# The high halves of a weight group at two places of ScalarE's queue

**Profiler page.** One profiled execution on the slowest core, in us unless ns is written; L12 is line 12 of the kernel. 1 busy time (PEld: TensorE's weight loads), 2 busy tenths in 40 slices (PEclk: granted clock), 3 DMA queues, 4 the chain that ended last, 5 costly groups with the idle time before them and its releaser, 6 DMA issues. The chain is left out here.

```text
span 662.4 us, 10348 instructions
## 1 busy us (share of the span) xinstructions
PE 636.5 (96%) x3700; PEld 521.5 (79%) x3700; DVE 392.7 (59%) x986; ACT 355.8 (54%) x818; POOL 241.4 (36%) x209
## 2 busy tenths in 40 slices
PE   6999999999999999999999999999999999999996
PEld 4977887777778767679998897777777876776996
DVE  4322775986868558640381249679787765764124
ACT  4522734585465586862353454456655648678121
POOL 1443343345043781023416433343424359300330
PEclk9999999998999999999999999999999999999999
DMA  8447967553452403212372587644535222130202
GB/s 261 127 138 227 269 206 230 194 160 89 97 140 72 139 1 116 76 28 101 98 223 64 171 261 228 173 137 118 169 84 128 77 82 79 64 128 1 96 33 96
DMA packets 78589, 85.78 MB, mean 129 GB/s; under 512 B 21013, under 2 KB 62229, under 8 KB 78537
## 3 DMA queue, kind: packets, MB, share of 16 engines
q1 hardware_dynamic: 78537, 85.11, 42.9%
HBM read 70.38 MB, written 13.94 MB: 127 GB/s over the span
## 5 line engine op out<-in xcount | busy, mean ns | idle before, releaser
L727 POOL TENSOR_TENSOR w_low<-w_raw,w_high 128x512 fp32r<-128x512 f32 (+2 forms) x156 | 198.9, 1306 | 346.2 <-ACT w_high L769 346.1
L1343 PE MATMUL bank<-uT,w_high 128*128 128x512 f32 x400 | 160.4, 401 | 1.7 <-DVE cqlow L1145 0.9
L1345 PE MATMUL bank<-uT,w_low 128*128 128x512 f32 x400 | 158.6, 397 | 0.0
L1344 PE MATMUL bank<-uT,w_high 128*128 128x512 f32 x400 | 158.3, 396 | 0.0
L882 ACT ACTIVATE probs<-probs,negmax 128x128 f32<-128x128 f32 (+3 forms) x160 | 88.7, 558 | 53.9 <-DVE negmax L1187 52.9
L769 ACT ACTIVATE w_high<-w_raw 128x1024 fp32r<-128x1024 f32 (+2 forms) x78 | 76.4, 1030 | 27.6 <-DMA w_raw<-in_w_out 24.3
L1343 PEld LDWEIGHTS bank<-uT,w_high 128*128 128x128 f32 x400 | 75.8, 189 | 19.6 <-issue 3.3
L1345 PEld LDWEIGHTS bank<-uT,w_low 128*128 128x128 f32 x400 | 75.4, 189 | 17.8
L1344 PEld LDWEIGHTS bank<-uT,w_high 128*128 128x128 f32 x400 | 75.6, 189 | 16.0
L1343 PE MATMUL bank<-w_high,mix 128*128 128x256 f32 x256 | 72.4, 283 | 0.0
L1344 PE MATMUL bank<-w_low,mix 128*128 128x256 f32 x256 | 71.8, 280 | 0.0
(11 more groups left out here) (167 smaller groups left out, 1016.8 us busy)
## 6 DMA issues: line engine op xcount, KB each, us to landing
w_raw<-in_w_in SPq DMA_DIRECT2D x27, 1024.0 KB, 5.4
w_raw<-in_w_out SPq DMA_DIRECT2D x8, 1024.0 KB, 4.8
parts_dram<-staging SPq DMA_DIRECT2D x12, 512.0 KB, 6.9
strips<-strips_dram SPq DMA_DIRECT2D x24, 256.0 KB, 4.9
dqk<-parts_dram SPq DMA_DIRECT2D x24, 256.0 KB, 4.2
hX<-in_x SPq DMA_DIRECT2D x8, 512.0 KB, 5.8
qidx<-parts_dram SPq DMA_DIRECT2D x12, 256.0 KB, 4.2
w_raw<-in_w_in SPq DMA_DIRECT2D x4, 512.0 KB, 5.7
```

What stands on the lines that cost most here:

```text
L727: ins = nc.gpsimd.tensor_tensor(w_low[:, s, ks, 0:w], w_raw[:, s, ks, 0:w], w_high[:, s, ks, 0:w].bitcast(F32), ALU.subtract)
L1343: nc.tensor.matmul(out_ap, lh, rh, start=start, stop=False)
L1344: nc.tensor.matmul(out_ap, lh, rl, start=False, stop=False)
L1345: return nc.tensor.matmul(out_ap, ll, rh, start=False, stop=stop)
```

**Timings so far.**

| what | before |
|---|---|
| median of three runs | 665.01 us (664.68 to 666.29) |
| the profiled execution's own time | 664.22 us |
| its span | 662.4 us |
| TensorE matmul busy | 636.5 us (96%) |
| VectorE busy | 392.7 us (59%) |
| ScalarE busy | 355.8 us (54%) |
| GpSimd busy | 241.4 us (36%) |
| `w_high` on ScalarE (L769) | 78 halves, 76.4 us, 1030 ns each |
| `w_low` on GpSimd (L727) | 156 instructions, 198.9 us, 1306 ns each |

**Reference program.**

```python
for layer in range(DEPTH):
    u = rms_norm(h, norm_pre[layer])
    proj = u @ w_in[layer]
    ...
    y_a = mla_branch(...) * jax.nn.silu(a_g)
    y_b = dilated_branch(b_q, b_k, b_v, bias_b) * jax.nn.silu(b_g)
    y_c = sparse_branch(c_q, c_k, c_v, c_qi, c_ki, c_wi, bias_c, k_top) * jax.nn.silu(c_g)
    y_d = diff_branch(...) * jax.nn.silu(d_g)
    y = jnp.concatenate([y_a, y_b, y_c, y_d], axis=-1) @ w_out[layer]
    h = h + rms_norm(y, norm_post[layer])
```

**Change tried.**

`second_halves` gives each group from the fourth on (number 3 to 18 of the layer) a later step, the next `unit`, `lead` or `pv` in the list, if there is one. At the old step ScalarE makes only the first half of `w_high`; the second half is made at the later step. Queue order on the other engines is unchanged. A `lead` has no work of its own on ScalarE, so where the later step follows directly as a `lead`, ScalarE's queue stays as it was. For group 13 (`bv`) the old step is `unit cqq 1`, the new one for the second half is `pv 1`, with `scores 5 0 2` and `turn 4 0` in between. For group 17 they are `pv 3` and `lead ga 1`, with `scores 10 0 1` and `aweights` in between.

```diff
+def second_halves():
+
+    at = {}
+    for s, groups in CONVERT_AT.items():
+        for g in groups:
+            if 3 <= g < NGI + 3 and s in STEPS:
+                later = [t for t in STEPS[STEPS.index(s) + 1:] if t[0] in ("unit", "lead", "pv")]
+                if later:
+                    at.setdefault(later[0], []).append(g)
+    return at
+
+
+SECOND_HALF_AT = second_halves()
+PARTED = [g for groups in SECOND_HALF_AT.values() for g in groups]
...
-            def high(g):
+            def high(g, halves=(0, 1)):
                 if g >= DEPTH * NG:
                     return
                 wait_w_loaded(act, g)
                 w = WIDTH[g % NG]
-                for half in range(2):
+                for half in halves:
...
                 if kind not in ("y01", "y"):
+                    for g in SECOND_HALF_AT.get(step, ()):
+                        high(l * NG + g, (1,))
                     for g in CONVERT_AT.get(step, ()):
-                        high(l * NG + g)
+                        high(l * NG + g, (0,) if g in PARTED else (0, 1))
```

**Effect.** The edit cost 0.95% of the run time.

The kernel after took 670.0 us (median of 11 runs, 665.69 to 674.67), the kernel before beside it 664.68 us (11 runs, 661.61 to 666.73). The ratio is 1.0095, with a 95% interval from 1.0073 to 1.0116: slower by 6.3 us by the ratio (the medians lie 5.3 us apart). The profiled execution of the kernel after has a span of 669.4 us (its own time 671.17 us), 7.0 us more than that of before. TensorE is busy for 637.2 us (before 636.5), ScalarE for 355.9 us (before 355.8), VectorE for 392.8 us (before 392.7): no work was added, so the loss is in waits and in TensorE's granted clock (the share of its full speed that the chip lets it run at).

What follows compares the result with a forecast made beforehand. The prediction took TensorE to bound the kernel (busy 636.5 of 662.4 us). It summed 665.0 + 2.0 (`dsq` delayed) - 0.4 (branch A's weights freed) = 666.6 us, range 664.5 to 668.8.

Steps and rivals of the forecast that it cites:

- TensorE bounds the kernel: Whole kernel: TensorE busy 636.5 of 662.4 us, never waiting for `w_low`; conversions count only through what follows in ScalarE's queue.
- a risk on the slower side: First product of `bq`: a late second half could make TensorE wait for `w_low`; no size given.
- The second half of `bv` delays `dsq`: ScalarE between a transposed copy and `dsq`: `dsq` and `ckk` shift 1.0 us, once a layer, 2.0 us in all.
- The second half of `w_out`'s second group: ScalarE ahead of branch A's weights: 1.0 us leaves the way, giving back 0.2 us a layer, 0.4 us in all.
- The rival: TensorE's gaps behind ScalarE (2.9 us over eight waits) go, `dsq`'s delay is absorbed: near 663.5 us; no separate chance given.
- The sum: Whole kernel: 665.0 us plus 2.0 us for `dsq` minus 0.4 us at branch A, 666.6 us.

**Why the prediction was wrong.**

The forecast was 666.6 us, with a range from 664.5 to 668.8; measured were 670.0 us, against 664.68 us for the kernel before.

**The main cause of the slower time is that two of the moved second halves came too late: that of the weight group `bq`, for GpSimd and through it for TensorE, which is the larger part in the profile, and that of `bv`, which stood ahead of `dsq` (the squares of branch D's output).** In ScalarE's queue the second half of `bq`'s high part fell behind two transposed copies and six exponentials and started 4.1 us later in layer 0. GpSimd stood idle for 2.54 us between its two pairs of `w_low` (the rest that GpSimd writes), and TensorE, which before had found `w_low` ready with 0.09 us to spare in layer 0 and 2.22 us in layer 1, waited 2.69 us and 0.64 us. In the profile TensorE fell back by 5.3 us at these two places (1.5 us of it through its clock) and by 1.9 us at the two uses of `dsq`, and the whole span was 7.0 us longer. With only `bq` moved the kernel took 670.52 us against 665.5 (ratio 1.0077, 1.0053 to 1.0101); with its half moved behind a single instruction (0.5 us) it took 664.8 us (0.9999, 0.9977 to 1.0022). With only `bv` moved it took 669.29 us (1.0060, 1.0037 to 1.0082), so by the times alone the two cannot be ranked. With both left whole and all others moved it took 666.17 us against 665.56 (1.0002, 0.9986 to 1.0018).

**TensorE bounds the kernel, none of its waits is for `w_low`, and so a conversion counts only through what stands behind it in ScalarE's queue.** TensorE does bound the kernel; the conclusion about the conversions is the step that failed. A wait that is absent from a profile says that the slack is not negative, not how large it is. The slack was in the trace: GpSimd's last `w_low` of `bq` ended at 128.78, and TensorE's first product of `bq` started at 128.87. The late half of `bq` was named as a risk on the slower side, but it had no term in the sum; a subtraction of those two times would have shown that it needs one. Moving a half by 4.1 us, with 1.6 us of it hidden behind GpSimd's first pair (which ran until 126.44 in the profile after, and would have had the second half by 124.8), leaves 2.5 us of idle GpSimd, and with 0.09 us of slack nearly all of that is TensorE's.

**The second half of `bv` delays `dsq` by 1.0 us, once and not twice, in each layer: 2.0 us.** The mechanism was right: TensorE waited 0.96 us for `dsq` in each layer, and the wait for `ckk` behind it stayed at 0.38 us. The price in time was too small. With only `bv` moved the kernel was 3.8 us slower at the median (669.29 against 665.5), where the two waits are 1.9 us. Its mean granted clock was 0.9908 over nine executions against 0.9937 over 27, and by an estimate from these (0.0029 of 665 us) that is worth the other 1.9 us. In two profiled executions TensorE fell to half its clock for 3.4 us, starting 2.3 to 2.7 us behind the end of this wait. The Trainium skill, in "TensorE: Matmul & The Clock Gate", section "What's actually happening", has the gate follow how busy TensorE has been lately, with a half and a full setting only; the rows at 0.50 and 1.00 agree.

**The second half of `w_out`'s second group leaves the way of branch A's weights and gives back 0.2 us a layer.** It did: the wait of 0.29 us at the spread of branch A is gone in both layers. A like cost on the other side was missed: the second half of `w_out`'s first group now holds up a transposed copy, and TensorE waits 0.44 us for it in each layer. The two about cancel.

**The rival: halves that let other work pass take away gaps behind ScalarE, and the kernel ends at 663.5 us.** They took none away but that 0.29 us: the waits for transposed copies rose from 2.9 to 3.8 us.

**The sum** had 2.0 us for `dsq` and 0.4 us given back. In the profile TensorE lost 2.9 us at the first use of `bq` in layer 0, 1.5 us to the clock right behind it, 0.9 us at the same place in layer 1, and 0.9 and 1.0 us for `dsq`; the copies and branch A come out at about nothing. That is 7.2 us, and TensorE was 0.2 us ahead when the first of these came: 7.0 us. The clock had no term in the forecast. In this pair of profiles it happens to be even over the whole span (0.993 in both, as before has a stretch at half clock at 80.3 us that after has not), but the kernels in which `bq` or `bv` was held up had means from 0.990 to 0.992 over their executions, and the two in which neither was had 0.994 and 0.995, as the kernel before had 0.993 and 0.994 beside them.

**What to carry to other kernels.**

When work is moved later in an engine's queue, look up the last reader in the trace and subtract: the end of the last producer from the start of the first consumer. An absent wait stood for 0.09 us of slack in layer 0 here and for 2.22 us at the same place in layer 1. A helper chain with a stage in between (here ScalarE, GpSimd, TensorE) could be fed in halves here without a measured loss (0.9999, 0.9977 to 1.0022) when the second half arrived before the middle stage had used up the first. And a stall of TensorE can be worth more than its length: two waits of 0.96 us went with 4.0 us of time (2.5 to 5.5) and a lower mean clock.

**What the runs showed of the hardware.**

A stall of TensorE under 3 us was followed by half clock in one execution (2.69 us, then 0.50 of full speed for 3.2 us, 1.5 us lost) and not in another (2.74 us, then full speed). So was a gap of 0.97 us with eight matmuls of two columns each and another gap of 0.39 us behind it: half clock after it in both layers of the profile with `bq` and `bv` moved (and in layer 1 of the one with all but `bq` moved), full clock in both layers of the profiles with only `bv` and with all groups moved. A wait of 1.0 us near 79 us was followed by half clock in the profile before and by full clock in the one after, so such stretches belong to the kernel before as well. What decides between them no run here shows. The clock does show in the spread: the eleven executions of the kernel after had mean granted clocks from 0.987 to 0.996 and the one at 0.987 took 674.67 us, the fastest of the three at 0.996 took 665.69 us.

The time of the load of `w_raw` for `bq` in layer 0 differed from execution to execution: the first half of the high part started between 122.08 and 123.95 us. Only 0.09 us is left over at this place. In the three profiles without the long distance in which the first half started 0.7 to 1.4 us later than in the profile before, TensorE waited 0.3 to 1.1 us for `w_low`, even where the two halves are made together.
